# Gate operands of an encoder block loaded in parts, and two more PSUM banks at the end of the projection

## The diff under test

`load_h` takes a part now: a quarter (two of eight slices of the inner dimension, 256 KB) of one half. The quarters of half 0 are issued one for each batch 5 to 8, those of half 1 in batches 9 to 12, where both whole halves of 1 MB were issued at batch 9. The load of `wgc[2]` is issued in three parts (three, three and two slices of 128 KB) at GpSimd's batches 13, 14 and 15, where it was one load of 1 MB at batch 13. The waits of the gates count the parts. At the end of the projection, the turned tiles 10 and 11 of block 2 take banks 0 and 1 in place of 6 and 7, are issued ahead of the last tile's transposes of q and k, and their copies stand ahead of the copies of those; the exponential of the sink, with its table load, moves behind the first u tile of block 3. The attention's scores also wait for the copies of block 2.

```diff
@@ -167,7 +167,11 @@
             return 6 if i < 8 and i % 2 else 0
 
         def X_bank(blk, j):
-            return (6, 7, 5, 3)[j - 8] if blk == 3 else 6 + j % 2
+            if blk == 3:
+                return (6, 7, 5, 3)[j - 8]
+            if blk == 2 and j >= 10:
+                return j - 10
+            return 6 + j % 2
 
 
         attnT = view(R1, [4, L])
@@ -426,7 +430,7 @@
                     m, pu = blk * 4 + j // 2, bank(6 + j % 2)
                     if j < 2:
                         if blk >= 1:
-                            PE.wait_ge(X_dve if j else X_act, 2 * blk)
+                            PE.wait_ge(X_dve if j else X_act, 2 * blk - (blk == 3))
                     else:
                         PE.wait_ge(ucm_dve if j % 2 else ucm_act, m)
                     if blk == 0 and j == 0:
@@ -438,8 +442,12 @@
                     g4, pX = j - 8, bankb(X_bank(blk, j))
                     PE.wait_ge(ucm_act, 4 * (blk + 1))
                     PE.wait_ge(ucm_dve, 4 * (blk + 1))
-                    if g4 >= 2 and blk < 3:
+                    if g4 >= 2 and blk < 2:
                         PE.wait_ge(X_dve if j % 2 else X_act, 2 * blk + 1)
+                    if g4 == 2 and blk == 2:
+                        PE.wait_ge(hT_done, NT)
+                        PE.wait_ge(rope_dve, NT - 1)
+                        PE.wait_ge(rope_act, NT - 1)
                     if g4 == 2 and blk == 3:
                         PE.wait_ge(QT_done, NT)
                         PE.wait_ge(KT_done, NT)
@@ -458,9 +466,9 @@
                     qk_tr(i - 1)
                 for blk, j in u_tiles(i):
                     u_tile(blk, j)
-            qk_tr(NT - 1)
             u_tile(2, 10)
             u_tile(2, 11)
+            qk_tr(NT - 1)
             for j in range(12):
                 u_tile(3, j)
 
@@ -539,6 +547,8 @@
             PE.wait_ge(kz_set, 1)
             PE.wait_ge(k1_in, 16)
             PE.wait_ge(k0_set, 1)
+            PE.wait_ge(X_act, 6)
+            PE.wait_ge(X_dve, 6)
             scores(0)
             for it in range(len(its)):
                 b, o = it // 4, it % 4
@@ -566,9 +576,9 @@
         def pe_gate(q):
             n, m = gate_tile(q)
             if q % 16 == 0 or q == 104:
-                PE.wait_ge(hg_in[n % 2], 16 * (n // 2 + 1))
+                PE.wait_ge(hg_in[n % 2], 48 + 16 * (n // 2 + 1))
             if q < 16 and q % 4 == 0:
-                PE.wait_ge(wg_in[q // 4], 16)
+                PE.wait_ge(wg_in[q // 4], 128 if q // 4 == 2 else 16)
             if q == 3:
                 PE.wait_ge(attn_done, 64)
                 PE.wait_ge(kev_done, 16)
@@ -848,12 +858,13 @@
                 for blk, j in u_tiles(i):
                     if j % 2 == 0:
                         u_tile(blk, j)
+            u_tile(2, 10)
             kt(NT - 1)
-            A.preload_act_table_set("exp_and_others")
-            A.activation(out=esf, in_=C("sink"), func=AF.Exp).then_inc(es_exp, 1)
-            u_tile(2, 10)
             for j in range(0, 12, 2):
                 u_tile(3, j)
+                if j == 0:
+                    A.preload_act_table_set("exp_and_others")
+                    A.activation(out=esf, in_=C("sink"), func=AF.Exp).then_inc(es_exp, 1)
 
         def act_attn():
             def probs(it):
@@ -1214,8 +1225,8 @@
                     pre7()
                 if i == 24:
                     pre8()
+            u_tile(2, 11)
             qt(NT - 1)
-            u_tile(2, 11)
             coefs()
             for j in range(1, 12, 2):
                 u_tile(3, j)
@@ -1506,9 +1517,10 @@
             PL.wait_ge(tab_ready, 1)
             PL.wait_ge(utr_done, 16)
             for b in range(16):
-                if b == 13:
+                if b >= 13:
                     PL.wait_ge(score_done, scores_through(47))
-                    load_w(win_d[:, 2304:2816], wgc[2], wg_in[2])
+                    for kc in ((0, 1, 2), (3, 4, 5), (6, 7))[b - 13]:
+                        PL.dma_start(out=wgc[2][:, kc], in_=win_d[kc * 128:(kc + 1) * 128, 2304:2816]).then_inc(wg_in[2], 16)
                 for p in range(4):
                     n = 4 * b + p
                     _, _, kb_, cb, _ = table_part(b, p)
@@ -1676,8 +1688,9 @@
                     src = bass.AP(tensor=kp_d.tensor, offset=b * 15872 + (8 - 8 * kt) * 32, ap=[[32, 8], [992, 16], [1, 512]])
                     SP.dma_start(out=kpr[b % 2][:, kt].rearrange("p t g k -> p (t g k)"), in_=src).then_inc(kb_in[b % 2], 16)
 
-            def load_h(n):
-                SP.dma_start(out=hTg[n], in_=hT_d[0][:, :, n * 512:(n + 1) * 512]).then_inc(hg_in[n], 16)
+            def load_h(n, part):
+                ks = slice(part * 2, part * 2 + 2)
+                SP.dma_start(out=hTg[n][:, ks], in_=hT_d[0][:, ks, n * 512:(n + 1) * 512]).then_inc(hg_in[n], 16)
 
             def turn_ao(n):
                 SP.wait_ge(attn_done, 2 * n + 2)
@@ -1693,10 +1706,12 @@
                 store_tab(b)
                 if b < 14:
                     store_k(SP, b, kp_out[b % 2])
-                if b == 9:
+                if 5 <= b < 9:
+                    SP.wait_ge(score_done, scores_through(15))
+                    load_h(0, b - 5)
+                if 9 <= b < 13:
                     SP.wait_ge(score_done, scores_through(31))
-                    load_h(0)
-                    load_h(1)
+                    load_h(1, b - 9)
                 if b == 14:
                     SP.wait_ge(pv_done, 64)
                     for k in range(2):
```

## What the kernel has to compute

```python
def reference(x, norm1_g, w_in, ...):          # x: (8, 4096, 1024) float32
    h = rmsnorm(x, norm1_g[layer])
    proj = h @ w_in[layer]                     # (1024, 3328)
    q, k, v, u, g_attn, g_ssm = jnp.split(proj, SPLITS, axis=-1)   # 512|128|128|512|1024|1024
    q = partial_rope(...); k = partial_rope(...)
    attn = windowed_gqa(q, k, v, attn_sink[layer])        # 8 heads, 2 kv heads, |i-j| <= 128
    ssm = bidirectional_s5(u, ...)                        # 32 groups x 16 channels, 64 states
    merged = (jax.nn.sigmoid(g_attn) * (attn @ w_attn_branch[layer])
              + jax.nn.sigmoid(g_ssm) * (ssm @ w_ssm_branch[layer]))
    x = x + merged @ w_out[layer]
    h2 = rmsnorm(x, norm2_g[layer])
    x = x + (jax.nn.silu(h2 @ w_ffn_gate[layer]) * (h2 @ w_ffn_up[layer])) @ w_ffn_down[layer]
    return rmsnorm(x, norm_f_g)
```

## Where the time went without the edit

| what | value |
|---|---|
| time, median of 3 runs | 2134.79 us (1993.73 to 2185.48) |
| the profiled execution's own time | 1856.25 us |
| its span, slowest core (5) | 1855.2 us |
| spans of the 8 cores | 1840.8 to 1855.2 us |
| granted TensorE clock, mean of each core | 0.992 to 0.997 |
| TensorE busy | 1783.1 us, 96% |
| VectorE, ScalarE, GpSimd busy | 830.4, 673.7, 380.2 us |
| DMA moved | 235.79 MB, mean 127 GB/s |

### Its profile

The page is one execution under the profiler, slowest core; times in us unless marked ns, Lnnn a source line. Parts: engine busy times, 40 slices in busy tenths (PEclk is TensorE's granted clock), DMA queues, the critical chain, the costliest instruction groups (busy, mean ns, idle before and its releaser), DMA issues.

```text
span 1855.2 us, 30488 instructions; the slowest of 8 cores (1840.8 to 1855.2 us)
## 1 busy us (share of the span) xinstructions
PE 1783.1 (96%) x9992; PEld 895.1 (48%) x9992; DVE 830.4 (45%) x1431; ACT 673.7 (36%) x1252; POOL 380.2 (20%) x412
## 2 busy tenths in 40 slices
PE   6999898899999989999999999999999999999998
PEld 3666554455555544444444444444444444444443
DVE  5887687646666535656622222222223222232212
ACT  4754699777777651010012121211212122121111
POOL 2001344345455513333400000000000000000000
PEclk9999999899999999999999999999999999999999
DMA  9635456865444488999696230302213121130101
GB/s 238 187 104 137 105 152 170 169 184 180 148 139 152 132 204 268 282 236 287 167 212 121 80 80 35 102 23 98 62 46 96 30 97 52 46 108 29 69 1 57
DMA packets 133575, 235.79 MB, mean 127 GB/s; under 512 B 60882, under 2 KB 92145, under 8 KB 126705
## 3 DMA queue, kind: packets, MB, share of 16 engines
q1 hardware_dynamic: 95665, 165.13, 29.3%
q0 software_dynamic: 24608, 28.87, 11.0%
q10 hardware_dynamic: 13152, 39.85, 5.7%
HBM read 174.59 MB, written 76.01 MB: 135 GB/s over the span
## 4 chain that ended last, share of the span: by engine, by line
PE 87%; DMA 4%; DVE 3%; issue 3%; ACT 2%; POOL 1%; DVEq 0%; ACTq 0%; SPq 0%; POOLq 0%
PE psum L775 16%; PE psum L758 16%; PE psum L763 16%; PE psum L582 11%; PE psum L707 6%; PE psum L693 6%; PE psum L435 2%; PE psum L475 2%; PE psum L407 2%; DMA arena<-arena 2%; PE psum L679 2%; PE psum L599 1%; PE psum L478 1%; PE psum L496 1%; PE psum L409 1%
## 5 line engine op out<-in xcount | busy, mean ns | idle before, releaser
L758 PE MATMUL psum<-arena 128*128 128x512 bf16 x1408 | 332.6, 379 | 1.7 <-DVE arena L1417 1.3
L763 PE MATMUL psum<-arena 128*128 128x512 bf16 x1408 | 332.6, 379 | 0.0
L1458 DVE TENSOR_TENSOR arena<-psum,arena 128x512 bf16<-128x512 f32 x176 | 121.6, 691 | 429.6 <-PE psum L763 418.2
L775 PE MATMUL psum<-arena 128*128 128x512 bf16 x1408 | 305.2, 379 | 0.0
L1017 ACT ACTIVATE arena<-psum 128x512 f32<-128x512 f32 x176 | 104.7, 596 | 438.3 <-PE psum L758 435.7
L582 PE MATMUL psum<-arena 128*128 128x512 bf16 x1024 | 231.9, 379 | 9.8 <-ACT arena L925 9.6
L758 PEld LDWEIGHTS psum<-arena 128*128 128x128 bf16 x1408 | 137.6, 98 | 168.3 <-issue 2.6
L775 PEld LDWEIGHTS psum<-arena 128*128 128x128 bf16 x1408 | 137.8, 98 | 166.1
L763 PEld LDWEIGHTS psum<-arena 128*128 128x128 bf16 x1408 | 137.7, 98 | 166.2
L1572 POOL TENSOR_SCALAR arena<-arena 128x1 f32<-128x1 f32 x64 | 12.2, 190 | 851.1 <-ACT arena L1025 517.4
L582 PEld LDWEIGHTS psum<-arena 128*128 128x128 bf16 x1024 | 99.1, 98 | 118.9 <-issue 12.3
(11 more groups left out here) (145 smaller groups left out, 2191.1 us busy)
## 6 DMA issues: line engine op xcount, KB each, us to landing
arena<-x SPq DMA_DIRECT2D x64, 512.0 KB, 7.0
arena<-x2s SPq DMA_DIRECT2D x64, 512.0 KB, 4.4
tabs<-arena SPq DMA_DIRECT2D x16, 1024.0 KB, 4.5
arena<-tabs SPq DMA_DIRECT2D x32, 512.0 KB, 4.8
sgs<-arena ACTq DMA_DIRECT2D x16, 1024.0 KB, 6.3
arena<-sgs SPq DMA_DIRECT2D x16, 1024.0 KB, 11.5
x2s<-arena ACTq DMA_DIRECT2D x32, 512.0 KB, 8.3
y<-arena SPq DMA_DIRECT2D x32, 512.0 KB, 2.6
```

The costliest lines, as they stand in the source:

```text
L758: ins = PE.matmul(bank(mo % 2), lhsT=wfg[mo // 4][:, k, ms], rhs=hh[:, k, :], start=k == 0, stop=k == 7)
L763: ins = PE.matmul(bank(2 + mo % 2), lhsT=wfu[mo // 4][:, k, ms], rhs=hh[:, k, :], start=k == 0, stop=k == 7)
L775: ins = PE.matmul(bank(4 + half), lhsT=aT[:, mo, sub * 128:(sub + 1) * 128], rhs=wfd[mo // 4][:, mo % 4, half * 512:(half + 1) * 512], sta ...
L1458: DV.tensor_tensor(out=aT[:, mo, :], in0=bank(2 + mo % 2), in1=sgf[mo % 2], op=ALU.mult).then_inc(aT_done, 1)
```

## Timing with the edit

New time over old: 0.9953, so close to no change.

The ratio of the times after to before is 0.9953, with a 95% interval of 0.9943 to 0.9963: the change takes about 8.7 us off 1857 us. The median after is 1848.06 us (8 runs, lowest 1846.21 us). In some executions (12 of 54 of the kernel before, 1 of 8 of the kernel after) a die runs at a lower granted clock and the time is up to 18% longer, and the ratios, and means over several executions, leave these out. The kernel before takes 1856.43 to 1859.27 us in this comparison, where the three timed runs that stood before the prediction took 1993.73 to 2185.48 us.

The account below looks back on a forecast made before the run. TensorE, 96% busy, was taken to bound the kernel; 12 to 13 us plus 2 to 3 us made about 15 us of 1855.2 us, scaled to about 17 us: 2134.79 us becomes 2118 us, range 1985 to 2175 us.

Parts of the forecast that it names:

- Loads in a burst make the transposes late, about 14.7 us; 12 to 13 us come back: Attention, batches 9 to 13: activations' and weight's loads, 3 MB, cost about 14.7 us; in parts, 12 to 13 us return.
- The four attention output buffers give a batch of slack: Attention: the four `ao` buffers hold one batch of slack, so a delay of 1 to 2 us should vanish.
- The end of the projection gives 2 to 3 us: End of the projection: the 1.92 us wait for bank 6's copy goes, with a little clock: 2 to 3 us.
- After the attention TensorE is busy nearly throughout, so what comes earlier stays gained: Stages after the attention: TensorE is busy nearly throughout, so the sum of about 15 us stays gained.
- The timed runs lie 15% above the profiled execution; scaled by that, 2118 us, and the range from their spread: Whole kernel: scaled by 15%, the gain is about 17 us, 2134.79 us becomes 2118 us; runs before spread over 190 us.
- The rival named: Attention: each of eleven parts stalls about 2 us, 22 us against 14.7 us saved, ending at about 2143 us.

## Review

### Why the prediction was right about the cause and wrong about the time

**Main cause.** The saving, ratio 0.9953 or about 8.7 us, comes from two stalls of TensorE that the change removes. The larger one stood in the attention: the activations of the gates, two loads of 1 MB each, were issued in one burst ahead of the transposes and table stores of the same queue, and a third load of 1 MB, a weight, followed on another queue. With only the activations' loads cut into quarters, the attention took 143.9 us in the mean of the cores against 150.8 us before, and with the whole change 143.7 us. The smaller one stood at the end of the projection, where TensorE waited for banks of its output memory, PSUM, and then ran at half clock; with that part alone the attention's first matmul came at 200.0 us against 204.5 us. By the times, all loads in parts without the projection's edits gave 0.9970, and the projection's edits alone 0.9988. The activations in quarters with the projection's edits, and the weight left whole, gave 0.9955, the same as the whole change.

**"Loads in a burst make the transposes late, about 14.7 us; 12 to 13 us come back": right in cause, nearly right in size for the slowest core.** Its attention went from 157.5 us to 143.7 us (core 5 in both). But core 5 was the worst of eight. The four batches behind the burst (of four attention steps each), 35.3 us where nothing is loaded, took 50.0 us there and 44.4 us in the mean of the cores, so the mean core had 9.1 us to win and won 6.7 us. Nor was the delay all idle time: on core 5 TensorE waited for 11.0 us in it and lost about 3.9 us more to the half clock (busy for 38.29 us at a mean clock of 0.86, against 34.42 us at full clock for four batches without delay). The Trainium skill, page DMA: Bandwidth & Descriptors, section Queues, rings and completion order, says that descriptors of one ring are consumed in order. The first transposes behind the burst agree with it: the loads landed by 317.2 us, and these only then, at 319.2 and 320.5 us. The next pair was late with no load of its own queue ahead of it, beside the weight's load on the other queue, so order in one queue is not the whole of it; with the weight alone in parts the attention took 147.3 us. The rows are of the kernel before, with the median time to landing last: the transposes land in 2.5 us in the median while nothing is loaded (250 to 302.5 us) and in 10.5 us in the burst and behind it (302 to 345 us).

```profile
arena<-arena SPq DMA_TRANSPOSE x12, 2.5
```

```profile
arena<-hTs SPq DMA_DIRECT2D x2, 1024.0 KB, 9.5
arena<-w_in POOLq DMA_DIRECT2D x1, 1024.0 KB, 19.1
...
arena<-arena SPq DMA_TRANSPOSE x6, 10.5
```

**"The four attention output buffers give a batch of slack": the wrong buffers.** VectorE waited for a table store (16.0 us in two waits on core 5), not for a transposed output. What ran out were the two buffers of tables. The conclusion that a delay of 1 to 2 us vanishes held for the first four quarters: 35.3 us for four batches on every core, as without loads. Behind the other four, with the weight's parts beside them, four batches took 37.7 us in the mean.

**"The end of the projection gives 2 to 3 us": too small.** The attention's first matmul came 4.2 us earlier in the mean of the cores. The waits of 1.92, 0.89 and 0.48 us went in good part, and the half clock behind them cost another 1.3 to 2.8 us in the last block (15.35 to 16.8 us for 64 matmuls, against 14.01 us).

**"After the attention TensorE is busy nearly throughout, so what comes earlier stays gained": the step of the gain that failed.** The prediction's terms give 14 to 16 us. At the end of the attention core 5 was 17.7 us ahead (362.0 to 344.3 us), and at the end of the kernel 12.5 us (1855.2 to 1842.7 us); the mean core was 11.3 us ahead and then 8.1 us. Two waits took most of it back. One is new: the scan's second or third group waits for its tables, 0.5 to 3.6 us on all eight cores (mean 2.0 us), where before none did. The load of the second group's tables is issued once the last table store has landed, and this came 14.3 to 17.4 us after a core's first gate matmul before, and 17.2 to 19.1 us after. Core 5 before, whose 16 matmuls of the first two groups run in one go, and core 6 after:

```profile
387.10 1.91 PE L599 MATMUL psum<-arena 128*128 128x256 bf16 x16
```

```profile
371.11 1.04 PE L609 MATMUL psum<-arena 128*128 128x256 bf16 x8
375.72 1.03 PE L609 MATMUL psum<-arena 128*128 128x256 bf16 x8 [3.58 <-DMA arena<-tabs]
```

The other was there and grew: at the second run of gate matmuls in the feed-forward, the mean over the cores went from 1.2 us to 2.1 us. The row is of core 4 after, the worst of that kernel:

```profile
939.92 1.89 PE L768 MATMUL psum<-arena 128*128 128x512 bf16 x8 [3.78 <-ACT arena L1028]
```

Together these are 2.9 of the 3.1 us that the stages after the attention lost in the mean. What made the second one longer is open. The table wait doesn't come from the bytes of the loads in parts: with them cut to a thirty-second, it stood on seven of the eight cores. It goes, in one profiled execution of each kernel, with how closely the cores leave the attention:

| spread of the cores' first gate matmuls | cores with the table wait |
|---|---|
| 16.3 us (before) | 0 |
| 9.5 us (projection's part alone) | 2 |
| 6.2 us (activations' part alone) | 4 |
| 6.0 us (the whole change with the weight's load whole) | 8 |
| 5.0 us (the whole change) | 8 |
| 4.9 us (weight's part alone) | 8 |
| 3.5 us (the whole change without the projection's part) | 8 |
| 2.4 us (the whole change, its loads left out) | 7 |

With all loads whole the cores were kept apart; otherwise they ask for the last weight and the first tables at nearly the same time. That is argued from this order, not shown: no run set the cores apart again by itself. And the metric takes the slowest of eight: with the activations in quarters alone the mean core gained 3.1 us, and the slowest 0.9 us, in the profiled executions.

**"The timed runs lie 15% above the profiled execution; scaled by that, 2118 us, and the range from their spread": the step that failed, and the largest error.** It took 2134.79 us, the median of three executions that all lay 7% to 18% above the profiled one, for the kernel's time. The next executions of the same kernel took 1856.43 to 1859.27 us but for one of 2069.16 us, and the changed kernel 1848.06 us in the median, below the whole range of 1985 to 2175 us. The profiled execution's own 1856.25 us was the level to start from, and 15 us off that would have given 1841 us, 7 us under what came. The rival named, that each of eleven parts costs 2 us, fell: with them left out the attention took 141.9 us against 143.7 us, so they cost 1.8 us in all.

### What to carry to other kernels

A large load ahead of small, urgent transfers in one queue costs what its last waiter pays: cut it to what the idle share of a period can take, and look for the fewest buffers behind it, not for the nearest. Price a stall of TensorE with the half clock that follows it: 1.3 to 2.8 us behind a longest wait of 1.9 us at the end of the projection, and about 3.9 us beside 11.0 us of waits in the attention. And before counting a gain as kept, look at what the next stage loads: here a wait of 0.5 to 3.6 us appeared on all eight cores that none had before, when they came out of the attention within 5.0 us of each other and not 16.3 us. Where timed runs lie far above the profiled execution, as three did here by 7% to 18%, find out which of the two the kernel takes before a time is forecast from either.

### What the runs showed of the hardware that was not expected

One stall of 1.9 us, close behind waits of 0.9 and 0.5 us, took the clock from 2.4 to 1.2 GHz on seven of eight cores and not on the eighth, with the same waits (1.92 us on core 1 as on core 5). The cores of one program, with equal work and equal loads, waited 1.3 to 11.0 us at the same matmul behind the same burst; with the loads left out, their attentions agreed within 1.3 us. So the late loads set most of the spread of 16.3 us with which the cores of the kernel before left the attention. Why one core paid eight times as much as another is not shown.
